# A transformer layer on one core: the order of the first block's loads, norm, turning and products, products of constants on TensorE, and 32 bytes in the table of tiles

## Chip, cores, metric

The program runs on one core of a Trainium2 chip. The metric is the time of one execution in microseconds (us) of device time. "Before" is the kernel as it stands, "after" the changed one. TensorE appears in the profile as PE (its weight loads as PEld), VectorE as DVE, ScalarE as ACT, GpSimd as POOL, and SyncE, which issues the loads, as SP.

## The reference

One layer over 256 tokens of width 2048, in float32:

```python
def reference(x, norm1_g, w_in, conv_a_w, conv_c_w, conv_c_b, ln_c_g, ln_c_b, w_out, ...):
    h = rmsnorm(x, norm1_g[l])
    u = h @ w_in[l]                                   # 2048 x 5632
    u_a, u_q, u_k, u_v, u_c = jnp.split(u, splits, axis=-1)
    y_a = short_conv_mixer(u_a, conv_a_w[l])          # bg * conv3(cg * xv)
    y_b = moba_attention(u_q, u_k, u_v)               # 8 heads, causal, with slopes
    y_c = conformer_conv_mixer(u_c, ...)              # gate, conv31, layer norm, silu
    x = x + jnp.concatenate([y_a, y_b, y_c], axis=-1) @ w_out[l]
    h = rmsnorm(x, norm2_g[l])
    x = x + hierarchical_moe(h, ...)                  # 32 experts, 2 of them for each token
    return rmsnorm(x, final_g)
```

## The kernel before

The tokens are two tiles of 128 (`T = 2`). The channels are 16 groups of 128 (`C = 16`). Products are made with float32r operands split in two parts, hi and lo, so that three float32r products stand for one float32 product. The weights of the projections come in blocks of 512 columns; a block is loaded in four chunks (`STAGES = 4`), each 128 partitions x 2048 elements, 1 MB, into `stage0` to `stage3` (`load`, L362). ACT makes the hi part of a chunk (`split_hi`, L374, which records its work at L377) and DVE the lo part (`split_lo`, L379, at L383).

**The start.** SP issues the two tiles of `x`, then five small tables of parameters (37 rows of 512 floats in all, the `par` loads at L404), then the gain `g1` (L405), then the four chunks of block 0, then the router's tables and the following blocks. ACT squares both tiles of `x` with a running sum (L607), DVE turns the sums into means (L859), ACT takes the root of both at once (L609), DVE the reciprocal (L861), and DVE scales the two tiles (L868). PE turns the parameter rows first (L1389, into bank 7), then, from `turn_all` (L1372), the scaled tiles: eight steps `k` of four 128x128 transposes (L1382), each step into half of the banks 4 to 7, so that steps 4 to 7 wait until DVE has emptied a bank. ACT writes the hi part of the turned rows (L617), DVE the lo part (L878). After `turn_all`, block 0's products begin.

**The blocks.** Five blocks of channels (`channels`, L1406: for each chunk 16 pairs of products, L1417 with 512 moving columns and L1418 with 256; in the last chunk L1420 and L1421 take the place of the pair of the last group), then twice q, k (`channels`) and v (`rows`, L1424, recorded at L1403) with attention, then four blocks of the output projection, also `rows`, whose stationary operands are the mixed rows `y_hi` and `y_lo`: 4 blocks x 16 groups x 2 tiles x 3 products = 384 products of 512 columns. `turned_chunks` (L1441) makes each chunk of block 0 wait for the turned rows that it reads.

**After that.** The router chooses the experts (PE fills its waits with products of constants, L1552 and L1565), the rows are sorted by expert with a product (L1570), and the 32 experts run one after the other from a ring of 9 slots of 2 MB. Each load of a slot waits until PE has used what was in it (`load_next`, L452); the first seven wait for steps of the output projection (L426 to L443), the next for steps of the sorting (L463).

**What sets the order.** Every engine's program is written out by hand and runs in order; engines wait on counters (semaphores) that the others raise. In the table of tiles (L83 to L195) tiles lie one behind the other, each rounded up to 32 bytes. `root_row` (L171) is 4 bytes a partition; behind it lie, among others, `ones_b` and `before_b` (the constants), `y_hi`, `y_lo` and `sorted_rows`. From the sizes, `y_hi` and `y_lo` start 32 bytes behind a multiple of 64. The turned rows `h_both`, the split weights `w_hi` and `w_lo`, and the sorting's `x_parts` and `pick` start at multiples of 64.

Of the kernel before, what the change touches and what calls it, by code (L numbers as in the profile page):

```python
# [5 lines left out]
ALU = mybir.AluOpType  # L6
# [52 lines left out]
KEEP_ROUTE, KEEP_PICK = 30, 24  # L59
GW = 8  # L60
# [12 lines left out]
def hybrid_moe_program(nc, a, out):  # L73

    with ExitStack() as ctx:
# [95 lines left out]
        root_row = sb("root_row", [P, 1])  # L171
# [40 lines left out]
        par_loaded = sem("par_loaded")  # L212
        router_loaded = sem("router_loaded")
# [112 lines left out]
        FIRST_CONSTS, MASK_CONSTS, ROUTE_CONSTS = 2, 4, 9  # L326
# [72 lines left out]
        def _(sp):  # L399
            for t in range(T):  # L400
                sp.dma_start(x_tok[:, t, :], a["x"][0, t * P:(t + 1) * P, :]).then_inc(x_loaded[t], 16)
            for row, src in ((R_WA, a["conv_a_w"][0]), (R_WC, a["conv_c_w"][0]), (R_CB, a["conv_c_b"]),
                             (R_LG, a["ln_c_g"]), (R_LB, a["ln_c_b"])):
                sp.dma_start(par[row:row + src.shape[0], :], src).then_inc(par_loaded, 16)  # L404
            sp.dma_start(g1[:, :], a["norm1_g"][0].rearrange("(p c) -> p c", c=C)).then_inc(par_loaded, 16)  # L405
            for n, c0 in enumerate(FIRST_BLOCKS):
                load(sp, n, columns(w_in, c0))
                if n == 0:
                    sp.dma_start(g2[:, :], a["norm2_g"][0].rearrange("(p c) -> p c", c=C)).then_inc(router_loaded, 16)
# [129 lines left out]
        def _(pool):  # L539
# [47 lines left out]
            pool.wait_ge(turned, C // 2)  # L587
            pool.memset(zT[:, :, 0:TAPS_A - 1], 0.0).then_inc(pads, 1)
# [4 lines left out]
        def _(act):  # L593
# [18 lines left out]
            act.wait_ge(par_loaded, 16 * 6)  # L612

            for k in range(C // 2):
                act.wait_ge(turned, k + 1)
                for i in range(2):
                    ins = nc.scalar.activation(hT_hi[:, 2 * k + i, :], bank[4 + k % 4][:, i * S:(i + 1) * S], ACT.Copy,  # L617
                                               scale=g1[:, 2 * k + i:2 * k + i + 1])
                ins.then_inc(turned_act, 1)

            def split_block(b, br, between):


                if b > 0:
                    split_hi(act, b, br, 0)
# [32 lines left out]
            for b, out_of_former in enumerate((nothing, a_out, gate_out, cg_out, xv_out)):  # L658
                split_block(b, b % 3, out_of_former)
# [97 lines left out]
            act.wait_ge(mean_sq, 2)  # L757
# [87 lines left out]
        def _(dve):  # L845
# [10 lines left out]
            def rstd_of(n):  # L856

                dve.wait_ge(sum_sq, 2 * n)
                V.tensor_scalar(MS, SS, 1.0 / D, EPS, ALU.mult, ALU.add).then_inc(mean_sq, 1)  # L859
                dve.wait_ge(root, n)  # L860
                link(V.reciprocal(RSTD, RT_))  # L861

            dve.sem_inc(att_copied, HALF_HEADS)


            rstd_of(1)
            for t in range(T):
                V.tensor_scalar(h_tok[:, t, :], x_tok[:, t, :], RSTD[:, t:t + 1], None, ALU.mult).then_inc(h_ready, 1)  # L868
            dve.wait_ge(par_turned, 1)
            V.tensor_copy(parT[:, :, :], bank[7][:, 0:J * N_PAR].rearrange("p (j n) -> p j n", j=J)).then_inc(par_ready, 1)  # L870
            split_lo(dve, 0, 0, 0)
            dve.wait_ge(par_loaded, 16 * 6)

            for k in range(C // 2):
                dve.wait_ge(turned_act, k + 1)
                for i in range(2):
                    c = 2 * k + i
                    ins = V.scalar_tensor_tensor(hT_lo[:, c, :], bank[4 + k % 4][:, i * S:(i + 1) * S], g1[:, c:c + 1],  # L878
                                                 hT_hi[:, c, :].bitcast(F32), ALU.mult, ALU.subtract)
                ins.then_inc(turned_dve, 1)  # L880
# [910 lines left out]
```

## Time and profile before

| what | value |
|---|---|
| time, median of 3 runs (lowest to highest) | 1338.48 us (1337.86 to 1338.5) |
| time of the profiled execution | 1340.45 us |
| span of the profiled execution, first to last instruction | 1338.6 us |
| granted TensorE clock, mean | 0.981 |
| PE busy | 1237.3 us, 92% |
| PEld, DVE, ACT busy | 645.0, 555.5, 284.2 us |
| DMA, mean over the span | 352 GB/s |
| chain that ended last | PE 58%, DMA 35%, DVE 3%, issue 2%, ACT 1% |

The profiled execution took 1.85 us more than its span, and 1.97 us more than the median of the runs. A busy PE is not a PE at its peak: its records contain the latency of a product, so the pace is read from the starts of neighbouring products, and the share of busy time is an average over stages with different limits.

### The profile page before, as it was taken

Reading aid. Unit: us, or ns where it says so; the run is one execution under the profiler, and the core shown is the slowest. Engines: PE = TensorE matmul, PEld = TensorE weight load, DVE = VectorE, ACT = ScalarE, POOL = GpSimd, SP = SyncE. Lnnn points to the kernel's source line nnn. Section 1 sums busy time; section 2 is a strip of 40 time slices with the busy share of each in tenths; the row PEclk is TensorE's granted clock in tenths of the full one; section 3 lists DMA queues with packets and bytes.
Section 4 is the critical chain, followed back from the end, with each engine's and each line's share of the span. In section 5 each row is a group of like instructions: output and inputs, shape, how many; then the busy total and the mean of one; then the engine's idle time right before and its main releaser. Section 6 shows DMA issues by size and latency. Waiting matters only on the chain.

```text
span 1338.6 us, 15622 instructions
## 1 busy us (share of the span) xinstructions
PE 1237.3 (92%) x5882; PEld 645.0 (48%) x5882; DVE 555.5 (41%) x977; ACT 284.2 (21%) x390; POOL 6.0 (0%) x27
## 2 busy tenths in 40 slices
PE   5999999999999999999999898898989898998995
PEld 4888888888884333333333333333333333333332
DVE  5476888775555332323232222322322232232234
ACT  5343444464432001100010000001000000100002
POOL 1000000000000000000000000000000000000000
PEclk9999999999989999999999999999999999999998
DMA  7655455447468999999999999999999999999995
GB/s 270 214 175 198 143 182 179 163 157 301 170 251 333 424 427 427 428 428 429 428 428 429 429 428 428 429 428 428 429 428 427 429 429 428 428 429 428 423 423 238
DMA packets 65168, 471.74 MB, mean 352 GB/s; under 512 B 6087, under 2 KB 6599, under 8 KB 37868
## 3 DMA queue, kind: packets, MB, share of 16 engines
q1 hardware_dynamic: 65132, 471.24, 86.2%
q8 instruction: 25, 0.41, 0.1%
q14 instruction: 11, 0.09, 0.0%
HBM read 469.13 MB, written 2.10 MB: 352 GB/s over the span
## 4 chain that ended last, share of the span: by engine, by line
PE 58%; DMA 35%; DVE 3%; issue 2%; ACT 1%; SPq 0%; DVEq 0%; ACTq 0%
DMA ring<-in_w_up 29%; PE bank L1600 19%; PE bank L1403 10%; PE bank L1417 8%; PE bank L1635 7%; DMA zone_u<-in_w_up 5%; PE bank L1648 4%; PE bank L1418 4%; PE bank L1570 1%; PE bank L1601 1%; DVE zone_u L920 1%; PE bank L1529 1%; PE bank L1421 1%; DMA x_tok<-in_x 1%; ACT gatesT L787 0%
## 5 line engine op out<-in xcount | busy, mean ns | idle before, releaser
L1600 PE MATMUL bank<-ring,win 128*64 128x512 f32 x816 | 375.0, 614 | 46.2 <-DMA ring<-in_w_up 32.1
L1601 PE MATMUL bank<-ring,win 128*64 128x512 f32 x816 | 372.5, 610 | 0.0
L1600 PEld LDWEIGHTS bank<-ring,win 128*64 128x64 f32 x816 | 111.6, 141 | 289.1 <-issue 267.9
L1417 PE MATMUL bank<-h_both,w_hi 128*128 128x512 f32 x540 | 193.4, 400 | 0.3 <-DVE w_lo L383 0.3
L1251 DVE SCALAR_TENSOR_TENSOR x_tok<-bank,gate_of,x_tok 128x512 f32<-128x512 f32 x256 | 174.4, 744 | 25.0 <-PE bank L1648 24.0
L1635 PE MATMUL bank<-ring,hiddenT 128*64 128x512 f32 x704 | 157.6, 600 | 13.2 <-ACT gatesT L787 12.7
L383 DVE TENSOR_TENSOR w_lo<-stage,w_hi 128x2048 fp32r<-128x2048 f32 x60 | 137.4, 2296 | 74.9 <-ACT w_hi L377 74.9
L1418 PE MATMUL bank<-h_both,w_lo 128*128 128x256 f32 x540 | 151.8, 281 | 0.0
L377 ACT ACTIVATE w_hi<-stage 128x2048 fp32r<-128x2048 f32 x60 | 115.0, 1918 | 132.6 <-PE bank L1418 84.9
L779 ACT ACTIVATE rows_now<-bank,root_row 64x512 f32<-64x512 f32 x32 | 21.8, 680 | 566.6 <-PE bank L1601 566.6
L1648 PE MATMUL bank<-y_rows,gatesT 64*128 64x512 f32 x512 | 126.9, 615 | 1.0 <-DVE y_rows L1275 1.0
L1244 DVE TENSOR_REDUCE root_row<-bank 128x1 f32<-128x256 f32 x32 | 13.6, 425 | 252.7 <-PE bank L1610 252.7
L1417 PEld LDWEIGHTS bank<-h_both,w_hi 128*128 128x128 f32 x540 | 102.0, 189 | 24.2 <-DVE w_lo L383 0.9
L1601 PEld LDWEIGHTS bank<-ring,win 128*64 128x64 f32 x816 | 110.6, 140 | 0.0
L1635 PEld LDWEIGHTS bank<-ring,hiddenT 128*64 128x64 f32 x704 | 55.5, 138 | 99.0 <-issue 90.3
L1418 PEld LDWEIGHTS bank<-h_both,w_lo 128*128 128x128 f32 x540 | 102.3, 190 | 1.7
L1258 DVE SCALAR_TENSOR_TENSOR rows_now<-bank,root_row,rows_now 64x512 f32<-64x512 f32 x32 | 24.2, 755 | 185.8 <-ACT rows_now L779 185.8
L1275 DVE COPY y_rows<-bank 128x512 f32<-128x512 f32 x32 | 22.1, 692 | 145.3 <-PE bank L1635 145.3
L1601 PE MATMUL bank<-zone_u,win 128*64 128x512 f32 x176 | 81.2, 615 | 0.0
L1600 PE MATMUL bank<-zone_u,win 128*64 128x512 f32 x176 | 78.0, 595 | 2.9 <-DMA ring<-in_w_up 2.9
L1635 PE MATMUL bank<-zone_u,hiddenT 128*64 128x512 f32 x320 | 70.9, 595 | 6.5 <-ACT gatesT L787 6.5
L1648 PEld LDWEIGHTS bank<-y_rows,gatesT 64*128 64x128 f32 x512 | 44.3, 186 | 62.6 <-issue 62.6
(239 smaller groups left out, 1014.0 us busy)
## 6 DMA issues: line engine op xcount, KB each, us to landing
ring<-in_w_gate SPq DMA_DIRECT2D x49, 2048.0 KB, 35.2
ring<-in_w_up SPq DMA_DIRECT2D x48, 2048.0 KB, 31.9
ring<-in_w_down SPq DMA_DIRECT2D x40, 2048.0 KB, 31.9
stage<-in_w_in SPq DMA_DIRECT2D x44, 1024.0 KB, 5.1
zone_u<-in_w_down SPq DMA_DIRECT2D x19, 2048.0 KB, 31.9
zone_u<-in_w_up SPq DMA_DIRECT2D x9, 2048.0 KB, 34.1
zone_u<-in_w_gate SPq DMA_DIRECT2D x9, 2048.0 KB, 35.4
stage<-in_w_out SPq DMA_DIRECT2D x16, 1024.0 KB, 5.0
```

The lines of the kernel that those rows point to most:

```text
L377: nc.scalar.activation(w_hi[(br + m) % PARTS][:, :], stage[m][:, :], ACT.Copy).then_inc(hi_made, 1)
L383: nc.vector.tensor_tensor(w_lo[i][:, :], stage[m][:, :], w_hi[i][:, :].bitcast(F32), ALU.subtract).then_inc(lo_made, 1)
L1251: V.scalar_tensor_tensor(at, bank[banks[n]][:, :], gate_of[:, h, bass.ds(t, 1)], at, ALU.mult, ALU.add).then_inc(returned, 1)
L1258: V.scalar_tensor_tensor(hidden[:, :], bank[0][UPPER, :], root_row[UPPER, :], silu_g[:, :], ALU.mult, ALU.mult).then_inc(hidden_ready, 1)
L1275: V.tensor_copy(y_rows[:, NB:HD], bank[5][:, :]).then_inc(y_dve, 1)
L1403: ins = M.matmul(dst, stationary, moving, start=start and i == 0, stop=stop and i == 2)
L1417: M.matmul(banks[j][:, :], hi[:, at], both, start=(c == 0), stop=False)
L1418: ins = M.matmul(banks[j][:, 0:S], lo[:, at], hT_hi[:, c, :], start=False, stop=False)
L1600: M.matmul(bank[0][0:W_ROWS, :], rows_of[:, c, 0:W_ROWS], gate[:, at], start=(c == 0), stop=(c == C - 1))
L1601: ins = M.matmul(bank[0][UPPER, :], rows_of[:, c, 0:W_ROWS], up[:, at], start=(c == 0), stop=(c == C - 1))
L1635: ins = M.matmul(bank[4 + n][upper * W_ROWS:(upper + 1) * W_ROWS, :], hiddenT[:, j * W_ROWS:(j + 1) * W_ROWS], (last if j >= 2 else first) ...
L1648: M.matmul(bank[banks[n]][:, :], gatesT[rows_at, h * P:(h + 1) * P], y_rows[rows_at, at:at + NB], start=True, stop=True).then_inc(scattere ...
```

## The change

- SP issues `g1` and the four chunks of block 0 ahead of the five parameter loads; `g1` has a counter of its own (`g1_loaded`).
- The norm goes tile by tile: square, mean, root, reciprocal and scaling of tile 0, then of tile 1.
- PE runs 64 products of constants as soon as the constants are there, turns tile 0 of steps 0 to 3, runs 16 more, turns tile 1 of steps 0 to 3, runs 40 more, and begins block 0's first chunk. Steps 4 to 7 are turned between the first and the second chunk. The parameter rows are turned ahead of the fourth chunk, and DVE copies them after the last lo part of block 0.
- ACT and DVE split the chunks of block 0 between the halves of the turned rows; POOL's clearing of the pads waits for the turned parameters.
- `root_row` takes 64 bytes, so that everything behind it moves by 32 bytes: `y_hi`, `y_lo` and `sorted_rows` to multiples of 64, the constants away from one.

```diff
-        root_row = sb("root_row", [P, 1])
+        root_row = sb("root_row", [P, 16])[:, 0:1]
...
-            for row, src in ((R_WA, a["conv_a_w"][0]), ... (R_LG, a["ln_c_g"]), (R_LB, a["ln_c_b"])):
-                sp.dma_start(par[row:row + src.shape[0], :], src).then_inc(par_loaded, 16)
-            sp.dma_start(g1[:, :], ...).then_inc(par_loaded, 16)
+            sp.dma_start(g1[:, :], ...).then_inc(g1_loaded, 16)
             for n, c0 in enumerate(FIRST_BLOCKS):
                 load(sp, n, columns(w_in, c0))
                 if n == 0:
+                    for row, src in ((R_WA, a["conv_a_w"][0]), ... (R_LB, a["ln_c_b"])):
+                        sp.dma_start(par[row:row + src.shape[0], :], src).then_inc(par_loaded, 16)
...
             pool.wait_ge(turned, C // 2)
+            pool.wait_ge(par_turned, 1)
             pool.memset(zT[:, :, 0:TAPS_A - 1], 0.0).then_inc(pads, 1)
...
-            act.wait_ge(mean_sq, 1)
-            nc.scalar.activation(RT_, MS, ACT.Sqrt).then_inc(root, 1)
+                act.wait_ge(mean_sq, t + 1)
+                nc.scalar.activation(RT_[:, t:t + 1], MS[:, t:t + 1], ACT.Sqrt).then_inc(root, 1)
             split_hi(act, 0, 0, 0)
...
+            turned_hi(range(4))
+            split_hi(act, 0, 0, 1)
+            split_hi(act, 0, 0, 2)
+            turned_hi(range(4, C // 2))
+            split_hi(act, 0, 0, 3)
...
+            def keep(n):
+                for i in range(n):
+                    M.matmul(bank[0][:, 0:P], ones_b[:, :], before_b[:, :], start=True, stop=True)
...
+            pe.wait_ge(consts, START_CONSTS)
+            keep(KEEP_START)
+            pe.wait_ge(h_ready, 1)
+            turn(range(4), 0)
+            keep(KEEP_ROOT)
             pe.wait_ge(h_ready, T)
-            turn_all()
+            turn(range(4), 1)
+            keep(KEEP_SPLIT)
...
             def turned_chunks(m):
+                if m == 1:
+                    for k in range(4, C // 2):
+                        for t in range(T):
+                            turn((k,), t)
                 pe.wait_ge(turned_dve, (m + 1) * CM // 2)
+                if m == STAGES - 1:
+                    turn_params()
...
+                if b == 1:
+                    pe.wait_ge(par_ready, 1)
```

**PE, the first rows of its program, before.** `zone_u` holds the scaled tiles and the parameter rows, `ident` the identity; the words in brackets are the counters waited for.

```order
L1389 MATMUL bank<-ident,zone_u 128x37 [waits par_loaded,consts]
L1389 MATMUL bank<-ident,zone_u 128x37 x3
L1382 MATMUL bank<-ident,zone_u 128x128 [waits h_ready]
L1382 MATMUL bank<-ident,zone_u 128x128 x11
L1382 MATMUL bank<-ident,zone_u 128x128 [waits par_ready]
L1382 MATMUL bank<-ident,zone_u 128x128 x3
L1382 MATMUL bank<-ident,zone_u 128x128 [waits turned_dve]
```

The same place in the changed kernel:

```order
L1387 MATMUL bank<-before_b,ones_b 128x128 [waits consts]
L1387 MATMUL bank<-before_b,ones_b 128x128 x63
L1395 MATMUL bank<-ident,zone_u 128x128 [waits h_ready]
L1395 MATMUL bank<-ident,zone_u 128x128 x7
L1387 MATMUL bank<-before_b,ones_b 128x128 x16
L1395 MATMUL bank<-ident,zone_u 128x128 [waits h_ready]
L1395 MATMUL bank<-ident,zone_u 128x128 x7
L1387 MATMUL bank<-before_b,ones_b 128x128 x40
L1440 MATMUL bank<-h_both,w_hi 128x512 [waits lo_made,turned_dve]
```

Sixteen of the 32 transposes and the parameters' four are gone from ahead of the first product of weights (L1417 before, L1440 now); 120 products of constants are there.

**DVE, the changed kernel, from the scaling of tile 1 on** (before, the copy of the parameters stood ahead of the first lo part, and all sixteen rows of turned lo parts followed that lo part in one run):

```order
L874 TENSOR_SCALAR zone_u<-x_tok,small 128x2048 [waits dve_step]
L385 TENSOR_TENSOR w_lo<-stage,w_hi 128x2048 [waits hi_made]
L884 SCALAR_TENSOR_TENSOR h_both<-bank,g,h_both 128x256 [waits turned_act,g1_loaded]
...
L884 SCALAR_TENSOR_TENSOR h_both<-bank,g,h_both 128x256
L385 TENSOR_TENSOR w_lo<-stage,w_hi 128x2048 [waits hi_made]
L884 SCALAR_TENSOR_TENSOR h_both<-bank,g,h_both 128x256 [waits turned_act]
...
L385 TENSOR_TENSOR w_lo<-stage,w_hi 128x2048 [waits hi_made] x2
L894 COPY parT<-bank 128x148 [waits par_turned]
L385 TENSOR_TENSOR w_lo<-stage,w_hi 128x2048 [waits hi_made,par_ready]
```

The copy of the parameters now stands behind the last lo part of block 0 and ahead of the first lo part of block 1, and waits there for PE.

## Rows read from the trace of the kernel before

**Rows 1.** Windows: us, PE, PEld, DVE, ACT, POOL busy (x), granted clock, DMA share, GB/s.
```profile
140.00:289.00 149.00, 148.06 (x806) 127.16 (x805) 125.79 (x230) 69.36 (x101) 0.00 (x0) 1.00 0.51 170
289.00:431.00 142.00, 138.05 (x680) 106.79 (x678) 73.98 (x155) 58.54 (x73) 0.00 (x0) 0.98 0.65 244
420.00:425.00 5.00, 5.00 (x26) 1.69 (x24) 3.64 (x21) 0.00 (x0) 0.00 (x0) 1.00 1.00 424
431.00:620.00 189.00, 184.78 (x846) 68.18 (x848) 64.50 (x139) 19.07 (x28) 0.00 (x0) 0.99 1.01 427
620.00:1338.00 718.00, 641.59 (x2864) 234.15 (x2860) 209.94 (x355) 73.24 (x117) 0.00 (x0) 0.97 0.99 419
```

**Rows 2.** Chain that ended last, first 24 us: start us, us, what.
```profile
1.23 6.89 DMA x_tok<-in_x
8.14 2.01 ACT zone_u L607 x2
13.35 2.84 PE bank L1382 x12
16.24 2.29 ACT h_both L617 x6
19.50 3.68 PE bank L1382 x16
```

**Rows 3.** Timeline, all engines, first 20 us: start us, us, engine, instruction, [idle before, releaser].
```profile
4.04 0.43 POOL L568 TENSOR_TENSOR from_b<-ones_b,before_b 128x128 bf16<-128x128 bf16 x1
5.65 1.91 ACT L607 ACTIVATE zone_u<-x_tok 128x2048 f32<-128x2048 f32 x1 [3.38 <-DMA x_tok<-in_x]
...
10.82 2.48 DVE L868 TENSOR_SCALAR zone_u<-x_tok,small 128x2048 f32<-128x2048 f32 x2
...
14.43 1.91 ACT L377 ACTIVATE w_hi<-stage 128x2048 fp32r<-128x2048 f32 x1 [3.84 <-DMA stage<-in_w_in]
...
16.37 2.29 DVE L383 TENSOR_TENSOR w_lo<-stage,w_hi 128x2048 fp32r<-128x2048 f32 x1 [2.85 <-ACT w_hi L377]
...
18.58 6.39 DVE L878 SCALAR_TENSOR_TENSOR h_both<-bank,g,h_both 128x256 fp32r<-128x256 f32 x16
```

**Rows 4.** Timeline of PE, products of block 0, and the first of block 1.
```profile
22.83 0.78 PE L1417 MATMUL bank<-h_both,w_hi 128*128 128x512 f32 x1
...
24.90 0.41 PE L1417 MATMUL bank<-h_both,w_hi 128*128 128x512 f32 x1
25.27 0.39 PE L1417 MATMUL bank<-h_both,w_hi 128*128 128x512 f32 x1
...
41.21 0.39 PE L1417 MATMUL bank<-h_both,w_hi 128*128 128x512 f32 x1
...
46.13 0.40 PE L1417 MATMUL bank<-h_both,w_hi 128*128 128x512 f32 x1
```

**Rows 5.** Windows, from the landing of x to 3.26 us later.
```profile
8.14:11.40 3.26, 0.00 (x0) 0.00 (x0) 0.92 (x3) 2.21 (x3) 0.00 (x0) 1.00 1.06 340
```

**Rows 6.** Chain that ended last, the turning of a block of mixed rows.
```profile
348.02 0.96 PE bank L1520 x8
```

**Rows 7.** Timeline of PE, products of constants in the router's stretch.
```profile
392.53 3.40 PE L1552 MATMUL bank<-before_b,ones_b 128*128 128x128 bf16 x30
395.72 0.23 PE L1557 MATMUL bank<-index,before_b 128*128 128x32 bf16 x1
...
396.90 1.04 PE L1565 MATMUL bank<-before_b,ones_b 128*128 128x128 bf16 x15
```

**Rows 8.** Windows, the start of that stretch.
```profile
390.00:395.00 5.00, 5.00 (x38) 5.00 (x38) 2.99 (x26) 2.52 (x4) 0.00 (x0) 0.51 1.04 441
```

**Rows 9.** Chain that ended last: 72 products of a v block, 72 of the output projection.
```profile
190.77 16.35 PE bank L1403 x72
...
331.15 16.88 PE bank L1403 x72
```

**Rows 10.** Line L1570 (sorting): engine, op, count: ns min/median/max, first and last start.
```profile
L1570 PE MATMUL bank<-pick,x_parts x64: 390/396/498, 398.4 to 413.2; 128*128 128x512 f32 x64
```

More of the change, by code:

```diff
@@ L59 @@
 KEEP_ROUTE, KEEP_PICK = 30, 24
+KEEP_START, KEEP_ROOT, KEEP_SPLIT = 64, 16, 40
 GW = 8
@@ L401, in _ @@
                 sp.dma_start(x_tok[:, t, :], a["x"][0, t * P:(t + 1) * P, :]).then_inc(x_loaded[t], 16)
-            for row, src in ((R_WA, a["conv_a_w"][0]), (R_WC, a["conv_c_w"][0]), (R_CB, a["conv_c_b"]),
-                             (R_LG, a["ln_c_g"]), (R_LB, a["ln_c_b"])):
-                sp.dma_start(par[row:row + src.shape[0], :], src).then_inc(par_loaded, 16)
-            sp.dma_start(g1[:, :], a["norm1_g"][0].rearrange("(p c) -> p c", c=C)).then_inc(par_loaded, 16)
+            sp.dma_start(g1[:, :], a["norm1_g"][0].rearrange("(p c) -> p c", c=C)).then_inc(g1_loaded, 16)
             for n, c0 in enumerate(FIRST_BLOCKS):
@@ L408, in _ @@
                 if n == 0:
+                    for row, src in ((R_WA, a["conv_a_w"][0]), (R_WC, a["conv_c_w"][0]), (R_CB, a["conv_c_b"]),
+                                     (R_LG, a["ln_c_g"]), (R_LB, a["ln_c_b"])):
+                        sp.dma_start(par[row:row + src.shape[0], :], src).then_inc(par_loaded, 16)
                     sp.dma_start(g2[:, :], a["norm2_g"][0].rearrange("(p c) -> p c", c=C)).then_inc(router_loaded, 16)
@@ L656, in xv_out @@
                     nc.scalar.activation(xvT[:, j, :], bank[4 + j][:, S:], ACT.Copy).then_inc(proj_act, 1)
-            for b, out_of_former in enumerate((nothing, a_out, gate_out, cg_out, xv_out)):
+            for b, out_of_former in enumerate((a_out, gate_out, cg_out, xv_out), 1):
                 split_block(b, b % 3, out_of_former)
@@ L868, in _, with turned_lo @@
+                dve.wait_ge(root, t + 1)
+                link(V.reciprocal(RSTD[:, t:t + 1], RT_[:, t:t + 1]))
                 V.tensor_scalar(h_tok[:, t, :], x_tok[:, t, :], RSTD[:, t:t + 1], None, ALU.mult).then_inc(h_ready, 1)
+            split_lo(dve, 0, 0, 0)
+            dve.wait_ge(g1_loaded, 16)
+            def turned_lo(ks):
+                for k in ks:
+                    dve.wait_ge(turned_act, k + 1)
+                    for i in range(2):
+                        c = 2 * k + i
+                        ins = V.scalar_tensor_tensor(hT_lo[:, c, :], bank[4 + k % 4][:, i * S:(i + 1) * S], g1[:, c:c + 1],
+                                                     hT_hi[:, c, :].bitcast(F32), ALU.mult, ALU.subtract)
+                    ins.then_inc(turned_dve, 1)
@@ L869, in _ @@
+            turned_lo(range(4))
+            split_lo(dve, 0, 0, 1)
+            turned_lo(range(4, C // 2))
+            for m in range(2, STAGES):
+                split_lo(dve, 0, 0, m)
             dve.wait_ge(par_turned, 1)
             V.tensor_copy(parT[:, :, :], bank[7][:, 0:J * N_PAR].rearrange("p (j n) -> p j n", j=J)).then_inc(par_ready, 1)
[L871 to L880, printed above, removed]
@@ L882, in split_block @@
             def split_block(b, br, between=None):
-                for m in range(1 if isinstance(b, int) and b == 0 else 0, 4):
+                for m in range(STAGES):
                     split_lo(dve, b, br, m)
@@ L1370, in _, with turn @@
             M = nc.tensor
-            def turn_all():
-                for k in range(C // 2):
-                    if k == 3:
-                        pe.wait_ge(par_ready, 1)
+            def keep(n):
+                for i in range(n):
+                    M.matmul(bank[0][:, 0:P], ones_b[:, :], before_b[:, :], start=True, stop=True)
+            def turn(ks, t):
+                for k in ks:
                     if k >= 4:
```

53 lines of the change are left out of this document (25 added, 28 removed).

## The prediction

> **What bounds the kernel now.** I read the windows by stage first, then the chain that ended last over the first 24 us, then the timeline of the start and the starts of PE's products. In the windows [rows 1] look at PE's busy time and the DMA share. From 140 to 289 us PE is busy in 148.06 of 149 us while DMA stands at 0.51: PE sets the pace. From 289 to 431 us it is PE again (138.05 of 142). From 420 us on DMA's share is 1.00 and stays there, and from 620 us on PE has gaps (641.59 of 718) and the loads of the experts set the end. These loads are released by PE's steps (a slot must have been used, a step of the sorting done), so whatever PE saves before 420 us starts the full stretch of DMA earlier by as much. I take time saved at the start one for one to the end.
>
> The start itself is a chain over four engines [rows 2]: x lands at 8.12, ACT squares, DVE scales, PE turns the first half until 16.2, ACT writes hi parts, DVE lo parts, PE turns the second half from 19.50 to 23.18. The first product of weights starts at 22.83 [rows 4]. The timeline shows what held the turned rows back [rows 3]: ACT's first hi part waits until 14.43 for chunk 0 of the weights, DVE's lo part follows at 16.37, and only at 18.58 does DVE begin its sixteen turned lo parts (6.39 us, 0.40 each).
>
> **The change, part by part.**
>
> *Loads.* Chunk 0 (1.05 MB) now stands ahead of the 37 parameter rows. In the 3.26 us behind the landing of x the engines moved 340 GB/s x 3.26 = 1.11 MB [rows 5], as much as chunk 0 has, and yet ACT got it only at 14.43 [rows 3]: I read this as most of it there and a part late. Ahead of the parameters I put its landing at 8.14 + 1.05/0.340 = 11.2. The bounds are 10.6 (at the 424 GB/s of [rows 1]) and 14.43 (nothing gained). The Trainium skill, page "DMA: Bandwidth & Descriptors", section on why a DMA increments its semaphore by 16, says that a DMA uses the largest number of engines up to 16 that divides its outer dimensions, so a table of 31 rows, or of one, goes through a single engine. By that rule 34 of the 37 rows sat in one engine's queue ahead of its share of chunk 0, which would make the late part one engine's; the window of [rows 5] agrees, and it speaks for the 11.2.
>
> *Norm by tile.* Tile 0's squares can begin at 5.65. From the end of the squares to the scaling takes 10.82 - 10.15 = 0.67 [rows 2, 3], so tile 0 is scaled from 8.3 to 9.6 and tile 1 from 10.82 to 12.06 instead of 13.30. This by itself is worth nothing, as ACT's hi part of chunk 0 (11.2 to 13.1) is later; it lets PE have the first eight groups turned by then.
>
> *The first product.* From the landing of chunk 0 to the first turned lo part it took 18.58 - 14.43 = 4.15; the first chunk needs four of the sixteen, 1.6 us. So 11.2 + 4.15 + 1.6 = 17.0, against 22.83: **-5.8**.
>
> *Moved turning.* Sixteen transposes now stand between the first and the second chunk, where PE would otherwise make products. Eight took 0.96 at full clock [rows 6]: 1.9 for sixteen; the four of the parameters, shorter ones, at most 0.5: **+2.4**. Behind them ACT and DVE must write eight lo parts (3.2) and the lo part of chunk 2 (2.29), which I find done at 29.4, and PE comes to chunk 2 at 17.0 + 5.5 + 1.9 + 5.5 = 30. This cover is 0.6 us; if it is gone PE waits by what is missing.
>
> *DVE's copy of the parameters* waits for PE's fourth chunk, at about 36. Queued behind it is the first lo part of block 1, 2.29, so done by 39, and PE wants it at about 41.7: nothing, with 3 us of cover. The parameters' loads, behind four chunks, have until 36. POOL's pads also follow at 36 and are wanted at the end of block 0.
>
> *Constants.* The constants' last tile is ready at 4.04 + 0.43 = 4.5 [rows 3]. At half clock one product takes (395.72 - 392.53)/30 = 0.106, at full clock about 0.056 (fifteen in 1.04 with the last one's latency of 0.22) [rows 7]. The 64 end by 11.3 even if all run at half clock; they lie beside the wait for tile 1. With the clock up, tile 1's transposes and the 40 end at 15.3 to 16.6, ahead of 17.0. What they buy: before, the clock was at 1.2 GHz until 24.90 (three pairs in 2.07) and then at 2.4 GHz (46 pairs from 25.27 to 41.21, 0.3465 each) [rows 4]. Three pairs at full clock take 1.04: **-1.0**. The other end: with the clock down for twice as long as before, +1.0.
>
> *The 32 bytes.* `rows` with the turned rows as the stationary operand, at multiples of 64, makes 72 products in 16.35 us; with the mixed rows, 32 bytes off, in 16.88 [rows 9]. Same line, same shapes, same moving tiles. If the start of the stationary tile is the cause, 384 x 0.53/72 = **-2.8**. The other end is 0: the sorting's product also has 512 columns, both its tiles start at multiples of 64, and it takes 396 ns at the median like the slow ones [rows 10]. I take the whole 2.8, as the v block is the nearest row in everything but the address. A loss elsewhere I leave out: what moved off 64 are short tables and constants, off the path.
>
> **Sum**: -5.8 + 2.4 - 1.0 - 2.8 = -7.2. Against the profiled execution's 1340.45: 1333.2. That execution is 1.97 above the median, so on the median of 1338.48 the forecast is **1331.3**.
>
> **Rivals.**
>
> *A, the rows keep their pace.* What slows the mixed rows is not the start of the tile. For it: the sorting [rows 10]. Against it: [rows 9]. Time: 1338.5 - 4.4 = 1334.1. The Trainium skill, page "SBUF — State Buffer", section Specifications, gives lines of 16 bytes, with a penalty for each crossing to a new line. By that rule an offset of 32 starts on a line as one of 64 does, the shift does nothing, and the time is A's; the sorting's row agrees, the v block's row is left unexplained by it.
>
> *B, chunk 0 doesn't land earlier*, because its first load is slow for another reason than the parameters. Then the first product comes at 14.43 + 4.15 + 1.6 = 20.2, worth -2.6 instead of -5.8, in all -1.2: 1334.5 with the gain of the rows, 1337.3 without it. For it: 14.43 is what the trace has; against: the bytes of [rows 5].
>
> *C, slower: the constants don't raise the clock.* Then 120 constants at 0.106 and sixteen transposes in 3.7 keep PE until 4.5 + 12.7 + 3.7 = 20.9, and the products begin at half clock there. With x us of them at half clock the sum is -1.9 + 2.4 - 1.0 + x/2, less 2.8 if the rows gain: slower than before from x = 1 without the rows' gain, from x = 6.6 with it. With the first chunk wholly at half clock (16 pairs at 0.69, 11 us) it is +5.0: 1343.5. For it: the window from 390 us has PE busy throughout with a granted 0.51 [rows 8]. Against: there the constants, begun at 392.53, ran at full clock from 396.90 on [rows 7].
>
> **Chances and range.** A measurement of this kernel can tell about 0.2%, 2.7 us, from no change, so faster means below 1335.8. Forecast 0.48; A 0.28; B 0.11, of which 0.06 with the rows' gain; C 0.05; other small mixtures near no change 0.08. Faster: 0.48 + 0.28 + 0.06 + 0.01 = 0.83; slower 0.05; within 0.12. The range goes from the forecast with chunk 0 at 10.6 and 0.3 less for the parameters, 1330.4, to A without the clock's 1.0, 1335.1, and 0.5 more on either side for the router's stretch, whose clock may fall at another moment: 1329.9 to 1335.6.
>
> **What would show it.** In the profile after: ACT's first hi part at about 11.2; DVE's first turned lo part at about 15.4; the first product of weights at 17.0 with pairs 0.35 apart from the start; sixteen transposes in about 1.9 ahead of the second chunk and no wait of PE ahead of the third; block 1 at about 41.7 instead of 46.13; 72 products of mixed rows in 16.4. DMA's full stretch should begin some 7 us earlier. I am wrong if chunk 0 still lands past 13, if PE waits between the chunks of block 0, if the mixed rows still take 16.9, or if block 1 comes 4 us earlier and the end doesn't.

## The result and the profile after

| | before | after |
|---|---|---|
| time, median of 13 runs | 1338.60 us (1337.86 to 1340.94) | 1335.37 us (1334.55 to 1336.21) |
| ratio of after to before, 95% interval | | 0.9973 (0.9965 to 0.9981) |
| profiled execution: time and span | 1340.45 and 1338.6 us | 1334.55 and 1332.8 us |

The ratio stands for 3.6 us less (2.5 to 4.7). That is 0.27%, past the 0.2% that can be told from no change, with the interval's near end at 0.19%; it is half of the 7.2 us that the prediction summed up. The time lies inside the range of the prediction, 4 us above its 1331.3.

First the start of the changed kernel, from its timeline of all engines (start, us, engine, instruction, idle time before it and its releaser), against [rows 3] and [rows 4]:

```profile
4.52 5.96 PE L1387 MATMUL bank<-before_b,ones_b 128*128 128x128 bf16 x64 [4.52 <-POOL from_b L570]
...
8.36 1.29 DVE L874 TENSOR_SCALAR zone_u<-x_tok,small 128x2048 f32<-128x2048 f32 x1
...
10.32 1.12 PE L1395 MATMUL bank<-ident,zone_u 128*128 128x128 f32 x8
...
10.95 1.91 ACT L379 ACTIVATE w_hi<-stage 128x2048 fp32r<-128x2048 f32 x1 [0.37 <-DMA stage<-in_w_in]
...
12.89 2.29 DVE L385 TENSOR_TENSOR w_lo<-stage,w_hi 128x2048 fp32r<-128x2048 f32 x1 [0.79 <-ACT w_hi L379]
...
13.17 2.40 PE L1387 MATMUL bank<-before_b,ones_b 128*128 128x128 bf16 x40
...
15.10 2.83 DVE L884 SCALAR_TENSOR_TENSOR h_both<-bank,g,h_both 128x256 fp32r<-128x256 f32 x7
...
16.81 0.50 PE L1440 MATMUL bank<-h_both,w_hi 128*128 128x512 f32 x1 [1.25 <-DVE h_both L884]
17.15 0.28 PE L1441 MATMUL bank<-h_both,w_lo 128*128 128x256 f32 x1
17.27 0.40 PE L1440 MATMUL bank<-h_both,w_hi 128*128 128x512 f32 x1
...
19.74 0.40 PE L1440 MATMUL bank<-h_both,w_hi 128*128 128x512 f32 x1
...
22.57 1.97 PE L1395 MATMUL bank<-ident,zone_u 128*128 128x128 f32 x16
24.30 0.48 PE L1440 MATMUL bank<-h_both,w_hi 128*128 128x512 f32 x1
...
35.77 0.43 PE L1414 MATMUL bank<-ident,zone_u 37*128 37x37 f32 x4
36.13 0.50 PE L1440 MATMUL bank<-h_both,w_hi 128*128 128x512 f32 x1
...
41.87 0.40 PE L1440 MATMUL bank<-h_both,w_hi 128*128 128x512 f32 x1
```

Read the places where one engine releases the next. Chunk 0 releases ACT at 10.95, ACT releases DVE at 12.89, DVE has four turned lo parts done 1.7 us behind 15.10, and PE begins at 16.81. From 17.27 to 19.74 lie seven pairs, 0.353 each, so the clock is up from the first product on (the granted clock is 1.00 from 9.20). Block 1 begins at 41.87, 4.26 earlier than in [rows 4].

Next the windows, of the router's stretch and of the whole rest, against [rows 1] and [rows 8] (columns as there):

```profile
386.00:392.00 6.00, 4.53 (x73) 4.18 (x72) 5.23 (x37) 4.24 (x9) 0.00 (x0) 1.00 1.01 427
...
425.00:620.00 195.00, 190.25 (x871) 70.37 (x873) 66.12 (x143) 19.66 (x29) 0.00 (x0) 0.99 1.01 427
620.00:1332.00 712.00, 634.82 (x2838) 231.10 (x2834) 208.73 (x352) 72.67 (x116) 0.00 (x0) 0.97 0.99 420
```

In the profiled execution before, the granted clock fell to 0.51 in that stretch [rows 8]; here it stayed at 1.00. From 425 us on DMA is full in both.

Last the chain of waits over the products of `rows`, L1426 here, against [rows 9] (the first row is a v block, the others are mixed rows):

```profile
186.36 16.35 PE bank L1426 x72
...
284.85 33.60 PE bank L1426 x144
...
326.71 16.87 PE bank L1426 x72
```

Seventy-two products of mixed rows take 16.87 us, as many as before. The 32 bytes changed nothing.

To see where the difference lies, take the same event in both traces and subtract. The first product of weights is 6.02 earlier, block 1 4.26, the first product of the v block, the first and the last mixed product each 4.41, the first product of the sorting 5.56, the end 5.80. So 4.26 us come from the start and 0.15 from the seventh block of pairs (0.351 a pair for 0.353); these 4.4 stand unchanged until the router's stretch. 1.15 come from that stretch, where the profiled execution before had the low clock and this one had not; 0.2 come later. I put the 1.15 down to the two executions and not to the change: of the 14 traces of this study three have the low clock in that stretch (the kernel before and the runs e2 and f2), and f3, which has the order of the kernel before, has not. The timed 3.6 (2.5 to 4.7) holds the 4.4, but not the 5.8.

### The profile page after: what moved, and what is told of

It is laid out like the page before. It is cut to its first block, busy times and chain, and to the rows that moved or that the text cites. A ratio compares the mean times of both kernels' runs of the same rounds, so it can differ in the third digit from the quotient of the medians.

```text
span 1332.8 us, 15865 instructions
## 1 busy us (share of the span) xinstructions
PE 1238.0 (93%) x6002; PEld 646.2 (48%) x6002; DVE 555.4 (42%) x979; ACT 284.1 (21%) x391; POOL 6.0 (0%) x27
## 4 chain that ended last, share of the span: by engine, by line
PE 58%; DMA 35%; DVE 3%; issue 2%; ACT 1%; SPq 1%; DVEq 0%; ACTq 0%
DMA ring<-in_w_up 27%; PE bank L1632 19%; PE bank L1426 10%; PE bank L1440 8%; DMA zone_u<-in_w_up 8%; PE bank L1667 8%; PE bank L1680 4%; PE bank L1441 4%; PE bank L1602 1%; PE bank L1633 1%; DVE zone_u L934 1%; DMA stage<-in_w_in 1%; PE bank L1444 1%; PE bank L1561 1%; ACT gatesT L797 1%
## 5 line engine op out<-in xcount | busy, mean ns | idle before, releaser
L1440 PE MATMUL bank<-h_both,w_hi 128*128 128x512 f32 x540 | 193.0, 399 | 1.5 <-DVE h_both L884 1.2
L1440 PEld LDWEIGHTS bank<-h_both,w_hi 128*128 128x128 f32 x540 | 101.5, 188 | 25.5 <-DVE h_both L884 1.4
```

Source lines behind the costliest of these rows:

```text
L1440: M.matmul(banks[j][:, :], hi[:, at], both, start=(c == 0), stop=False)
```

## The experiments

All times below are against the kernel before on the same chip. In us, the ratio's interval in brackets:

| run | median | ratio to before | us |
|---|---|---|---|
| e1_root_4 | 1334.97 | 0.9969 (0.9957 to 0.9981) | -4.2 |
| e2_root_128 | 1334.39 | 0.9966 (0.9952 to 0.9979) | -4.6 |
| e3_no_constants | 1336.80 | 0.9984 (0.9975 to 0.9993) | -2.1 |
| e4_params_first | 1340.54 | 1.0010 (1.0001 to 1.0020) | +1.3 |
| e5_all_turned_first | 1338.34 | 0.9990 (0.9981 to 0.9999) | -1.3 |
| e6_gap_filled | 1334.55 | 0.9960 (0.9946 to 0.9974) | -5.4 |
| e7_root_256 | 1332.99 | 0.9946 (0.9932 to 0.9960) | -7.2 |
| e8_one_root | 1335.96 | 0.9971 (0.9960 to 0.9983) | -3.9 |
| f1_root_512 | 1332.89 | 0.9947 (0.9932 to 0.9963) | -7.1 |
| f2_weights_moved | 1332.48 | 0.9945 (0.9930 to 0.9961) | -7.4 |
| f3_before_root_256 | 1336.29 | 0.9976 (0.9965 to 0.9986) | -3.2 |
| f4_sorting_too | 1331.93 | 0.9939 (0.9925 to 0.9953) | -8.2 |

The theory to test: the start gave what was forecast, the 32 bytes gave nothing. The rivals: the 32 bytes do pay, somewhere else; the start's gain comes from another part of the change than I said.

**The 32 bytes taken back.**

```diff
-        root_row = sb("root_row", [P, 16])[:, 0:1]
+        root_row = sb("root_row", [P, 1])
```

> The changed kernel with root_row back at 4 bytes, so that y_hi, y_lo and sorted_rows start 32 bytes behind a multiple of 64 again and nothing else differs. Theory (the shift does nothing; in the changed kernel's trace the mixed rows still start 0.233 us apart): mixed rows 0.233 apart, 72 of them in 16.8 to 16.9, time that of the changed kernel within 0.5 us, so 3.1 to 3.7 below the kernel before. Rival (the shift pays elsewhere, in the sorting or the experts): the time goes up by 1 or more with the mixed rows' pace unchanged. Second rival (the shift costs 1 or more because the constants and short tables left 64): the time falls to about 1334.3 or lower.

Measured: 1334.97, and from block 1 to the sorting every one of the events above within 0.06 us of the changed kernel's trace; the first product comes at 16.97 for 16.81. The mixed rows stay at 0.2333. The 32 bytes are worth nothing, here or elsewhere.

**128 and 256 bytes.** The kernel before has a v block and mixed rows that differ in pace [rows 9], so something sets it. Both products read their moving tile from `w_hi` and `w_lo`; the stationary one comes from `h_both` or from `y_hi` and `y_lo`. Each tile's start modulo 256 bytes, worked out from the sizes of the table of tiles: `h_both`, `w_hi`, `w_lo` and `x_parts` 192; `pick` 128; `y_hi` and `y_lo` 224 before, 0 after the change. The sizes fix the distances between the tiles; where the table itself begins isn't on record, and only the distances are used below.

```diff
-        root_row = sb("root_row", [P, 16])[:, 0:1]
+        root_row = sb("root_row", [P, 32])[:, 0:1]
```

> The changed kernel with root_row at 128 bytes, so that y_hi and y_lo start 64 bytes behind a multiple of 128, as h_both, w_hi and w_lo do. What is tested: whether the pace of a product hangs on how the stationary tile stands to the moving one modulo 128 (equal in the v block, which starts a product each 0.2267; unequal in the mixed rows and in the sorting, 0.2333 each). If so: mixed rows 0.2267 apart, first product of the sorting about 2.5 us earlier, time about 2.5 lower than the changed kernel's, near 1333. If the place of the tile doesn't matter (my expectation): 0.233 apart and the changed kernel's time within 0.5 us.

Measured: 0.2324 instead of 0.2333, 0.4 us over all mixed rows: neither answer. That is small, but no noise, since a pace repeats to a ns from block to block. So the next one went to 256 bytes, which puts `y_hi` and `y_lo` at 192 too:

```diff
-        root_row = sb("root_row", [P, 16])[:, 0:1]
+        root_row = sb("root_row", [P, 64])[:, 0:1]
```

> The changed kernel with root_row at 256 bytes, so that y_hi and y_lo stand to w_hi and w_lo as h_both does modulo 2048 bytes (with 128 bytes they did so modulo 128 alone, and the mixed rows were at 0.2324 instead of 0.2333). If the pace is a matter of how the two operands' addresses stand to each other: mixed rows at 0.2267 as in the v block, last mixed product 2.5 us earlier, time about 2.5 lower. If not (my expectation): 0.232 to 0.234 and the same time within 0.5.

Measured, from the chain of waits of that kernel:

```profile
284.61 32.69 PE bank L1426 x144
...
325.46 16.43 PE bank L1426 x72
```

My expectation was wrong. The mixed rows run at 0.2267 like the v block, apart from the first five to ten products of a block; the last mixed product comes 2.51 earlier than in the changed kernel's trace, and the time is 7.2 below the kernel before (5.4 to 9.1). Of the 2.51, 2.27 lie between the first and the last mixed product (95.42 us for 97.70). The rest came ahead of them, in the eighth block of pairs (0.347 a pair for 0.353), and belongs to this execution: e5 and e8 show the same there with the addresses of the changed kernel.

**How much must agree, and with what.** 512 bytes put the mixed rows at 192 modulo 256, but not modulo 512 where `w_hi` stands:

```diff
-        root_row = sb("root_row", [P, 16])[:, 0:1]
+        root_row = sb("root_row", [P, 128])[:, 0:1]
```

> The changed kernel with root_row at 512 bytes: y_hi and y_lo then stand to w_hi and w_lo as h_both does modulo 256 bytes, but not modulo 512 (with 256 bytes they did modulo 2048 and the mixed rows ran at 0.2267; with 128 bytes modulo 128 alone, 0.2324). If equality modulo 256 is enough: mixed rows 0.2267 apart, last mixed product 2.5 us earlier than in the changed kernel, time about 1333. If it takes 512 or more: 0.232 to 0.234 apart and about 1335.

Measured: 0.2267, from the first to the last mixed product 95.42 again, the last one 2.71 earlier, 1332.89. Modulo 256 is enough.

That leaves three readings: the relation of the two tiles, the place of the stationary one, the place of the moving one. To part them, `w_hi` and `w_lo` move by 128 bytes and `y_hi` and `y_lo` go with them, while `h_both` stays:

```diff
+            pad = early.enter_context(nc.sbuf_tensor("pad", [P, 32], F32))
             w_hi = [early.enter_context(nc.sbuf_tensor(f"w_hi{i}", [P, CW], F32R)) for i in range(PARTS)]
...
+        pad2 = sb("pad2", [P, 32])
         with ExitStack() as early:
             x_parts = early.enter_context(nc.sbuf_tensor("x_parts", [P, 2 * PIECE], F32R))
...
+        root_row = sb("root_row", [P, 64])[:, 0:1]
```

> The changed kernel with w_hi and w_lo moved up by 128 bytes, while h_both stays, and y_hi and y_lo moved to where they equal the moved w_hi and w_lo modulo 2048. Theory R (what counts is how the stationary tile stands to the moving one): the v blocks fall from 0.2267 to 0.232 or 0.233 and the mixed rows run at 0.2267. Theory S (the start of the stationary tile by itself, 192 modulo 256 being the good one): the v blocks stay at 0.2267 and the mixed rows, now at 64 modulo 256, run at 0.232 or 0.233. Theory M (the start of the moving tile): both run at 0.232 or 0.233. The time may be higher, since the blocks of channels read the same tiles with the roles swapped.

The chain of waits of that kernel, a v block and then mixed rows:

```profile
185.87 16.75 PE bank L1428 x72
...
285.06 32.68 PE bank L1428 x144
...
325.89 16.43 PE bank L1428 x72
```

The v block, whose own operand didn't move, is now the slow one (16.75 for 16.35), and the mixed rows are fast at another place than in the run with 256 bytes. Theories S and M fall; for these products what counts is how the stationary tile stands to the moving one. The sorting in this run adds a point. There the stationary tile is `x_parts` and the moving one `pick`; moved by 128 bytes, `x_parts` starts 192 instead of 64 behind `pick` modulo 256, and a product starts each 0.2289 instead of 0.2333. So 64 one way is not as slow as 64 the other way, as far as this one run shows. The blocks of channels, whose stationary and moving tiles stood alike before and no longer did here, were not slower for it (a pair in 0.351 against 0.353), so the relation doesn't carry over to products of 512 and 256 columns in turn. Why was not tried.

The Trainium skill, page "SBUF — State Buffer", section Specifications, gives lines of 16 bytes with a penalty for crossing to a new one. By that rule 64, 128, 256 and 512 bytes all start a tile on a line and the four kernels should keep one pace; the runs show 0.2333, 0.2324, 0.2267 and 0.2267, so here the measurement decides.

**The same in the kernel before,** `root_row` at 256 bytes and nothing else:

```diff
-        root_row = sb("root_row", [P, 1])
+        root_row = sb("root_row", [P, 64])[:, 0:1]
```

> The kernel before with root_row at 256 bytes and nothing else. Theory (the start of the program and the pace of the mixed rows add up): mixed rows 0.2267 instead of 0.2333, the last mixed product 2.5 us earlier than at 386.71, DMA's stream from 480 us on 2.1 us earlier as it was with 256 bytes in the changed kernel, time about 2.1 below the kernel before. Rival (the gain needs the earlier loads): the same time as before within 0.5.

Measured: mixed rows at 0.2267, the last mixed product 2.95 earlier, time 3.2 lower (1.9 to 4.7). Of the 2.95, 2.27 lie between the first and the last mixed product, as in the two runs above: the rows' gain needs nothing of the rest of the change. The other 0.68 came ahead of them and goes with the clock: in this execution the granted clock is 0.50 from 19.83 to 23.24 and 1.00 from then on, and the first three pairs of block 0 take 1.36 for 2.07.

**The parameters ahead of chunk 0 again.**

```diff
             for t in range(T):
                 sp.dma_start(x_tok[:, t, :], a["x"][0, t * P:(t + 1) * P, :]).then_inc(x_loaded[t], 16)
+            for row, src in ((R_WA, a["conv_a_w"][0]), ... (R_LG, a["ln_c_g"]), (R_LB, a["ln_c_b"])):
+                sp.dma_start(par[row:row + src.shape[0], :], src).then_inc(par_loaded, 16)
...
-                    for row, src in ((R_WA, a["conv_a_w"][0]), ... (R_LG, a["ln_c_g"]), (R_LB, a["ln_c_b"])):
-                        sp.dma_start(par[row:row + src.shape[0], :], src).then_inc(par_loaded, 16)
```

> The changed kernel with the five parameter loads ahead of chunk 0 again (g1 behind them, as before). Theory (the 37 rows hold chunk 0 up by some 3 us): ACT's first hi part at 13.9 to 14.4 instead of 10.95, first product 3.0 to 3.5 later than 16.81, block 1 about 45.2, time 3.0 to 3.5 higher than the changed kernel's, near the kernel before. Rival B (chunk 0 comes earlier for another reason, such as PE or ACT being ready sooner): hi part within 0.5 of 10.95 and no change of the time.

Its timeline, ACT and PE, and its windows from 8 us on:

```profile
14.55 1.91 ACT L379 ACTIVATE w_hi<-stage 128x2048 fp32r<-128x2048 f32 x1 [3.94 <-DMA stage<-in_w_in]
...
13.20 2.40 PE L1387 MATMUL bank<-before_b,ones_b 128*128 128x128 bf16 x40
20.42 0.80 PE L1440 MATMUL bank<-h_both,w_hi 128*128 128x512 f32 x1 [4.82 <-DVE h_both L884]
```

```profile
8.00:18.50 10.50, 7.28 (x106) 6.91 (x103) 5.06 (x6) 6.26 (x11) 0.00 (x0) 1.00 1.05 371
18.50:25.33 6.83, 4.91 (x15) 4.24 (x16) 5.63 (x10) 4.47 (x5) 0.26 (x2) 0.50 0.60 130
25.33:30.00 4.67, 4.67 (x33) 4.30 (x33) 0.17 (x1) 1.04 (x3) 1.11 (x2) 1.00 1.00 362
```

Chunk 0 reaches ACT at 14.55, 3.60 later: that half of the theory holds. The price was 2 us higher than I expected: block 1 comes at 47.40, 5.5 later, and the time is above the kernel before. The windows show the rest. The constants end at 15.6, PE stands idle for 4.82 (1.25 in the changed kernel), and the granted clock is at 0.50 (1.2 GHz) from 18.50 to 25.33, where the first pairs of block 0 are. So here the constants held the clock only with chunk 0 early: the two edits are not a sum.

The traces also show what was late. A chunk's counter goes up in sixteen steps as the chunk lands. With the parameters first, fifteen of chunk 0's steps come from 11.07 to 11.48 and the last at 14.53; in the kernel before it is fifteen by 11.39 and the last at 14.40; in the changed kernel all sixteen come from 10.63 to 10.93. So one step of sixteen was late, by 3 us. The Trainium skill, page "DMA: Bandwidth & Descriptors", section on why a DMA increments its semaphore by 16, says that a DMA goes over the largest number of engines up to 16 that divides the sizes of its slowest dimensions. By that rule a table of 31 rows goes through a single engine and holds up that engine's share of chunk 0; the fifteen and one agree with it.

**No constants at the start.**

```diff
-KEEP_START, KEEP_ROOT, KEEP_SPLIT = 64, 16, 40
+KEEP_START, KEEP_ROOT, KEEP_SPLIT = 0, 0, 0
```

> The changed kernel without the 120 products of constants at the start. Theory (they buy the clock, the term of -1.0): the transposes and the first pairs of block 0 run at half clock, pairs 0.69 apart for about as long as in the kernel before (three pairs) or up to ten pairs, block 1 starts 1.0 to 3.5 us later than at 41.87, the end by as much. Rival (the transposes alone raise the clock in time): block 1 at 41.87 within 0.3 and the same time as the changed kernel's.

Its timeline of PE:

```profile
17.02 0.80 PE L1440 MATMUL bank<-h_both,w_hi 128*128 128x512 f32 x1 [2.76 <-DVE h_both L884]
...
17.83 0.63 PE L1440 MATMUL bank<-h_both,w_hi 128*128 128x512 f32 x1
...
21.67 0.63 PE L1440 MATMUL bank<-h_both,w_hi 128*128 128x512 f32 x1
...
22.84 0.40 PE L1440 MATMUL bank<-h_both,w_hi 128*128 128x512 f32 x1
23.07 0.28 PE L1441 MATMUL bank<-h_both,w_lo 128*128 128x256 f32 x1
23.19 0.39 PE L1440 MATMUL bank<-h_both,w_hi 128*128 128x512 f32 x1
```

From 17.83 to 21.67 a pair takes 0.64, from 22.84 on 0.35. The record of the granted clock begins only at 22.67 in this trace, with 1.00 (at 24.91 in the kernel before, at 9.20 in the changed one); where a window shows 1.00 ahead of that, no record stands behind it, and it is the pace that tells the lower level. Block 1 comes at 44.39, 2.5 later; by the timed runs (2.1 gained, against 3.6 by the changed kernel and 4.2 by the run with 4 bytes) the loss is 1.5 to 2.1. The theory holds.

**All 32 transposes ahead of block 0.**

```diff
-            turned_hi(range(4))
+            turned_hi(range(C // 2))
...
-            turned_hi(range(4, C // 2))
...
-            turned_lo(range(4))
-            split_lo(dve, 0, 0, 1)
-            turned_lo(range(4, C // 2))
-            for m in range(2, STAGES):
+            turned_lo(range(C // 2))
+            for m in range(1, STAGES):
...
             turn(range(4), 1)
+            for k in range(4, C // 2):
+                for t in range(T):
+                    turn((k,), t)
             keep(KEEP_SPLIT)
...
-                if m == 1:
-                    for k in range(4, C // 2):
-                        for t in range(T):
-                            turn((k,), t)
```

> The changed kernel with all 32 transposes ahead of block 0 again, and all sixteen turned hi and lo parts in one run; everything else as changed. Theory (only eight of the sixteen turned lo parts, less the 1.97 of moved transposes, were taken off the path): first lo part of the turned rows at 15.1 as now, sixteen of them 6.4, so the first product at about 21.6 instead of 16.81, no transposes between the chunks, block 1 at 44.7 instead of 41.87, time about 2.8 above the changed kernel's. Rival (PE has too little to do in the longer wait, the clock falls as it did with the parameters first, and the first chunk runs at half clock): block 1 at 46 to 47, time 4 to 5 above.

Measured: first product at 21.78 and block 1 at 45.02, 3.15 later than in the changed kernel's trace (2.84 at the first mixed product, where the eighth block's shorter pace hides 0.33); 1.3 us below the kernel before, where the changed kernel is 3.6 below. The theory's 2.8 holds within 0.5. The granted clock was 0.50 from 15.93 to 19.34, but on PE only transposes ran then, and it was at 1.00 again for the constants behind them and for the first pair.

**One root for both tiles.**

```diff
+            act.wait_ge(mean_sq, T)
+            nc.scalar.activation(RT_, MS, ACT.Sqrt).then_inc(root, T)
...
+            dve.wait_ge(sum_sq, T)
+            V.tensor_scalar(MS, SS, 1.0 / D, EPS, ALU.mult, ALU.add).then_inc(mean_sq, T)
+            dve.wait_ge(root, T)
+            link(V.reciprocal(RSTD, RT_))
```

> The changed kernel with the norm of both tiles at once again, as in the kernel before. Theory (the norm by tile is worth nothing by itself, since ACT's and DVE's parts of chunk 0 end at 12.8 and 15.1 and the turned parts stand behind them): first product at 16.8 to 17.2, time the same within 0.4 us. Rival (the later turning, and with it a longer idle PE between its constants, costs the start or the clock): first product at 17.5 or later or first pairs at half clock, time 0.6 to 2.5 higher.

Measured: first product at 17.52, as the rival had it, and pairs at full pace. The forty constants begin at 15.27 there and end at 17.5, so it is they that hold the first product, not the turned rows. At block 1 and at the first product of the v block 0.5 of the 0.7 is left (0.18 at the first mixed product, with the eighth block at its shorter pace), and the time can't be told from the changed kernel's. By the trace the norm by tile is worth 0.5 us, as a part that lets the constants start earlier.

**The first expert's gap filled.**

```diff
             first_expert(3)
+            for i in range(32):
+                M.matmul(bank[2][:, 0:P], ones_b[:, :], before_b[:, :], start=True, stop=True)
             turn_hidden(0)
```

> The changed kernel with 32 products of constants into bank 2 between the first expert's gate and up products and its turned hidden rows, where PE stands idle for 1.81 us in every trace so far; 3 to 4 us after that gap the granted clock is 0.5 for 3.41 us in every trace so far. Theory one (PE sets the pace there): no drop of the clock near 425 us, the second expert's hidden rows are turned 1.7 us earlier, time about 1.7 lower than the changed kernel's. Theory two (from 416 us on the DMA engines are full, share 1.01, so PE's time there is worth nothing): the drop is gone and the time is the same within 0.5 us. If the drop stays, the gap isn't its cause.

The changed kernel's timeline of PE behind the gap, up to 432 us:

```profile
425.44 7.07 PE L1667 MATMUL bank<-ring,hiddenT 128*64 128x512 f32 x24 [0.56 <-issue]
```

and its DMA packets of the first 700 us:

```profile
DMA packets 45061, 207.33 MB, mean 296 GB/s; under 512 B 3847, under 2 KB 4359, under 8 KB 35116
```

The same in this kernel, with its window there between the two:

```profile
425.85 6.66 PE L1667 MATMUL bank<-ring,hiddenT 128*64 128x512 f32 x30 [0.56 <-issue]
```

```profile
425.00:429.00 4.00, 3.44 (x19) 1.53 (x20) 3.27 (x19) 0.16 (x1) 0.00 (x0) 1.00 1.01 416
```

```profile
DMA packets 45053, 207.20 MB, mean 296 GB/s; under 512 B 3847, under 2 KB 4359, under 8 KB 35116
```

The drop of the clock is gone (0.50 from 425.63 to 429.04 in the changed kernel), and of the products that begin by 432 us the rows count 30 for 24; PE is 1.3 us ahead from the second expert to the fourth, though this execution's first mixed product was 0.4 later. But no more bytes were moved by 700 us: theory two. The time, 1334.55, can't be told from the changed kernel's (0.9960 with 0.9946 to 0.9974, against 0.9973). So this 1.3 us of PE's time behind 420 us bought nothing that the bytes or the time show; the stream of loads sets the end, and what counts is when it starts. That gives another measure than the end of a profiled execution: 2.46 MB more by 700 us than before (207.33 against 204.87) at 429 GB/s is 5.7 us, for the 5.80 at the end. It holds the 1.15 of the router's stretch just as the end does.

**The sorting too.** `x_parts` stood 64 bytes off `pick` modulo 256, so a piece of 192 bytes goes between them, `root_row` takes 256, and more constants fill PE's waits in the router's stretch:

```diff
-KEEP_ROUTE, KEEP_PICK = 30, 24
+KEEP_ROUTE, KEEP_PICK = 48, 38
...
         pick = sb("pick", [P, T, SLOTS], F32R)
+        pad = sb("pad", [P, 48])
...
+        root_row = sb("root_row", [P, 64])[:, 0:1]
...
+            for i in range(10):
+                M.matmul(bank[2][:, 0:P], ones_b[:, :], before_b[:, :], start=True, stop=True)
             turn_block(BLOCKS - 1)
```

> The changed kernel with root_row at 256 bytes, 192 bytes more behind pick, so that x_parts equals pick modulo 2048 and h_both, w_hi, w_lo, y_hi and y_lo keep standing to each other as with 256 bytes, and more constants in PE's waits of the router's stretch (10 ahead of the last turned block, 48 instead of 30 and 38 instead of 24). Theory: the 64 products of the sorting run at 0.2267 instead of 0.2333, so from its first to its last product 14.4 instead of 14.80 us; no drop of the clock in the router's stretch; DMA's stream 0.3 to 0.4 us earlier than with 256 bytes alone; time 0.2 to 0.8 lower than that kernel's 1333.0. Rival: the sorting's pace hangs on something else and stays at 0.2333, and the time is that of 256 bytes alone or, where the constants outlast the waits, up to 0.5 higher.

The line of the sorting in this kernel (ns min/median/max), against [rows 10], then its share of the chain, 15.20 in the changed kernel:

```profile
L1605 PE MATMUL bank<-pick,x_parts x64: 387/389/504, 390.6 to 405.1; 128*128 128x512 f32 x64
```

```profile
390.64 14.84 PE bank L1605 x64
```

The sorting's products also take the short pace, which is the relation of the two tiles seen in a third place. The clock stayed up in the router's stretch, which one trace can't credit to the constants. By 700 us it had moved 208.34 MB, as many as with 512 bytes alone (208.34) and 0.2 us more than with 256 (208.26). Its 1331.93, 8.2 below the kernel before (6.3 to 10.0), is the lowest median; it can't be told apart from the 1332.5 to 1333.0 of the other three with aligned rows, but all four are faster than both kernels of this case: their intervals end at 0.9963 or lower, that of the change begins at 0.9965, which for two of them is close.

## Why the prediction was wrong

**Loads: right.** Chunk 0 at 10.95 for 11.2, first turned lo part at 15.10 for 15.4, first product at 16.81 for 17.0. The run with the parameters first shows the cause: without the earlier chunk 0 the first product comes 3.6 later, and block 1 5.5 later, as the constants' gain goes with it.

**Moved turning: right, a little less.** 1.97 by its row for 1.9 (1.73 from its start to the next product, 22.57 to 24.30), the parameters' four 0.36 (from 35.77 to 36.13) for at most 0.5, and PE didn't wait ahead of the third chunk.

**Constants: right in sign and mechanism, short in size.** They end ahead of the first product and the pairs run at full clock from the start. Without them the changed order loses 2.5 us at block 1, near the 2.0 between the term's two ends. Against the kernel before they gain less than the 1.0: block 0's pairs run at 0.353 here and at 0.3465 there, 0.4 us in all. How long that kernel's low clock lasts also differs between executions; in the kernel before with `root_row` at 256 bytes the first three pairs took 1.36, where the forecast counts on 2.07.

**Start in all: right, in part by luck.** -4.26 at block 1 and -4.41 up to the last mixed product, for -5.8 + 2.4 - 1.0 = -4.4. At block 1 the parts are -6.02 + 2.1 - 0.3: the first gave 0.2 more, the moved turning cost 0.3 less, and the rest, the constants, gave 0.7 less. These offset each other.

**The 32 bytes: the step that failed.** The term was -2.8 and measured 0: 72 mixed products in 16.87 as before, and the same time with the bytes taken back. I took it for the rows from [rows 9], by taking the stationary tile's distance from a multiple of 64 as what differs. [rows 10] spoke against it, with both tiles at multiples of 64 and the slow pace, and I set it aside as the farther row. The pace does depend on the addresses, but on the stationary tile's against the moving tile's, modulo 256: 192 against 192 in the v block, 224 against 192 in the mixed rows before, 0 against 192 after the change, 192 against 128 in the sorting. All three slow ones differ, which the sizes of the table of tiles would have told. With 256 bytes the term is -2.3 between the first and the last mixed product (by the bytes moved up to 700 us, 0.93 MB or 2.2 us), and with it the kernel reaches -7.2 (5.4 to 9.1); by the traces' parts it is -4.4 - 2.3 = -6.7.

**Rival A** is what happened: 1334.1 by its sum, 1335.37 measured, with 1333.9 to 1336.1 as the interval from 1338.6. B and C are excluded by the 10.95 and by the pairs at 0.353.

**The end against the start.** I took time saved at the start one for one to the end, and the traces bear it out where DMA's stream begins. I also allowed 0.5 us for the router's clock; between two executions it is 1.15, so the profiled pair shows 5.8 where the change gives 4.4.

## What to carry to other kernels

Where one line of products runs at two paces, write down the start of the stationary and of the moving tile modulo 256 for each before you name a cause, and include the rows that don't fit. Constants that hold a clock can be lost again in the wait behind them (1.25 us kept it here, 4.82 did not): cost them together with the load that ends that wait. Where a stream of loads sets the end, measure an edit by the bytes moved up to a fixed time beside the end of a profiled execution, and compare several traces of one order before a microsecond is credited to the edit.

## What the runs showed of the hardware that was not expected

- A float32r product of 128 by 128 stationary and 512 moving columns starts every 0.2267 us where both tiles start alike modulo 256 bytes (the v block, the mixed rows with 256 and 512 bytes, the sorting in the last run). It starts every 0.2333 where the stationary tile starts 32 behind the moving one (the mixed rows before) or 64 behind (the mixed rows after, the sorting), every 0.2324 to 0.2326 where 128 (the mixed rows with 128 bytes, the v block with the weights moved), and every 0.2289 where 192 (the sorting with the weights moved).
- A load of 1 MB can wait for its last sixteenth: fifteen of the sixteen steps of chunk 0's counter came by 11.39 and the last at 14.40 with the parameter tables ahead of it, all sixteen by 10.93 with them behind.
- Pairs of 512 and 256 columns have several paces at the same addresses: 0.3465 in block 0 of the kernel before [rows 4], 0.353 in block 0 after the change, 0.351 in the seventh block of the changed kernel and 0.347 in the eighth with 256 bytes. Which one a block falls into was not settled. It is up to 0.4 us for a block.
- The granted clock may be low for 6.8 us in the router's stretch in one execution and not in the next of nearly the same program; it cost 1.15 us in the kernel before, 1.1 in the run with 128 bytes and 0.7 in the one with the weights moved.
